# A streaming-encoder layer on one core: block products in another order, and weight tiles in two passes

## The edit

The first pair's (m = 0) products are taken in the order P1, P5, P2, P6, P3, P7, then P1 of the second pair, then P4 of the first. L12 and L22 of the first pair are split singly, and R21 is split ahead of R22 and T2. The slots and semaphore counts follow this, and so do the places of the steps on ScalarE and VectorE. A whole tile that isn't plain goes over k with the high weights first, and then over k with the low ones. One wait of ScalarE near the end is taken away.

```diff
-PRODUCTS = ((4, R11), (5, T1), (6, T2), (0, R22), (1, T3), (2, R21), (3, T4))
+PRODUCTS = {"P1": ("L11", R11), "P5": ("S1", T1), "P6": ("S2", T2), "P3": ("S4", R22), "P7": ("S3", T3),
+            "P2": ("L12", R21), "P4": ("L22", T4)}
+ORDER = [(0, p) for p in ("P1", "P5", "P2", "P6", "P3", "P7")] + [(1, "P1"), (0, "P4")] + \
+        [(1, p) for p in ("P5", "P6", "P3", "P7", "P2", "P4")] + \
+        [(m, p) for m in (2, 3) for p in ("P1", "P5", "P6", "P3", "P7", "P2", "P4")]
...
# TensorE
+        def add_low(b, k, pair):
+            hi, last = fo_tokens(k)[:, 0, :] if pair is fo else pair[:, 0, k, :], k == KT - 1
+            T_.matmul(gp[:, 2 * b, FROM:FROM + HALF], w_lo[:, b, k, :], hi[:, 0:HALF], start=False, stop=last,
+                      skip_group_check=True)
+            return T_.matmul(gp[:, 2 * b + 1, REST:REST + HALF], w_lo[:, b, k, :], hi[:, HALF:T], start=False, stop=last,
+                             skip_group_check=True)
...
         def products(n, b, pair, ready=None, start=0, k0=0, k1=KT, freed=None, plain=False, summed=None):
+            c = ordinal(n) if isinstance(n, int) else n
+            whole_tile = k0 == 0 and k1 == KT and not plain and not freed
             if k0 == 0:
-                pe.wait_ge(S["w_lo_done"], c + 1)
+                pe.wait_ge(S["w_hi_done" if whole_tile else "w_lo_done"], c + 1)
...
-                last = add_in(b, k, pair, plain)
+                last = add_in(b, k, pair, plain, not whole_tile)
...
+            if whole_tile:
+                pe.wait_ge(S["w_lo_done"], c + 1)
+                for k in range(KT):
+                    last = add_low(b, k, pair)
...
-            for m in range(4):
-                seven_products(q, m)
+            for m, p in ORDER:
+                block_product(q, m, p)
...
# in block_product, where a pair's P4 and the next P5 wait
+            elif p == "P5" and m:
+                pe.wait_ge(S["z_added"], outputs(q, m - 1, "Z12"))
+            elif p == "P4":
+                pe.wait_ge(S["z_added"], outputs(q, m, "Z22"))
...
# ScalarE, ff1
+                act.wait_ge(S["tmp_free"], N_FF + 16 * q + t - N_WA + 3)
+                AC(fo[:, 0, u, R21, :], rf[:, R21, :], ACT.Copy).then_inc(S["f_hi_done"], 1)
                 act.wait_ge(S["f_raw"], 12 * q + 3 * u + 2)
-                AC(fo[:, 0, u, R21:T2 + 1, :], rf[:, R21:T2 + 1, :], ACT.Copy).then_inc(S["f_hi_done"], 1)
+                AC(fo[:, 0, u, R22:T2 + 1, :], rf[:, R22:T2 + 1, :], ACT.Copy).then_inc(S["f_hi_done"], 1)
...
# ScalarE, the last eight tiles
-            if t == 0:
-                act.wait_ge(S["shift_done"], 2)
...
# VectorE, ff1
                     elif t == 6:
-                        op_lo(q, 0, 1)
-                        op_sums(q, 0, 1)
-                        op_sums(q, 0, 2)
-                        op_lo(q, 0, 2)
+                        op_lo(q, 0, "S1")
+                        s43_sums(q, 0)
+                        op_lo(q, 0, "L12", single=True)
...
                     f_sum(T3, R22, R12, "tmp_free", squared)
-                    f_sum(T4, R21, T2, "f_raw", 12 * q + 3 * u + 2).then_inc(S["f_raw"], 1)
+                    dve.wait_ge(S["f_hi_done"], 16 * q + 4 * u + 2)
+                    TT(fo[:, 1, u, R21, :], rf[:, R21, :], fo[:, 0, u, R21, :].bitcast(F32), ALU.subtract)\
+                        .then_inc(S["f_split"], 1)
...
-                    f_lo(q, t, R21, T2 + 1)
-                    dve.wait_ge(S["f_hi_done"], 12 * q + 3 * u + 3)
+                    f_lo(q, t, R22, T2 + 1)
+                    f_sum(T4, R21, T2, "f_raw", 12 * q + 3 * u + 2).then_inc(S["f_raw"], 1)
+                    if t == 7:
+                        op_lo(q, 0, "S4")
...
                     f_lo(q, t, T3, T4 + 1)
                     if t == 7:
-                        op_lo(q, 0, 3)
+                        op_lo(q, 0, "L22", single=True)
...
# VectorE, ff2
+                if m:
+                    op_lo(q, m, "S4" if m == 2 else "L12")
+                    dve.wait_ge(S["snapped"], 4 * i)
+                    add_residual(2 * m - 1, 1).then_inc(S["tmp_free"], 1)
                 if m < 3:
-                    dve.wait_ge(S["part_done"], 7 * i + 1)
-                    op_lo(q, m + 1, 0)
-                    op_sums(q, m + 1, 0)
+                    op_lo(q, m + 1, "L11")
+                    s12_sums(q, m + 1)
+                if m == 0:
+                    dve.wait_ge(S["snapped"], 4 * i + 1)
+                    z_add(q, m, "P2", alone, xp[:, 0, 0:HALF])
+                    s43_sums(q, m + 1)
                 dve.wait_ge(S["snapped"], 4 * i + 3)
-                z_add(i, 3, more, xp[:, 0, HALF:T])
+                z_add(q, m, "P3", more, xp[:, 0, HALF:T])
+                if m in (1, 2):
+                    s43_sums(q, m + 1)
                 if m < 3:
-                    op_sums(q, m + 1, 1)
-                z_add(i, 4, chain, xp[:, 1, HALF:T])
+                    op_lo(q, m + 1, "S1")
+                z_add(q, m, "P7", chain, xp[:, 1, HALF:T])
```

More of the change, by code:

```diff
@@ L57, with parts, operands, outputs @@
 TILE_ORDER = (0, 4, 1, 5, 2, 6, 3, 7)
-PRODUCTS = ((4, R11), (5, T1), (6, T2), (0, R22), (1, T3), (2, R21), (3, T4))
-BANK_C, BANK_A = 1, 3
+PRODUCTS = {"P1": ("L11", R11), "P5": ("S1", T1), "P6": ("S2", T2), "P3": ("S4", R22), "P7": ("S3", T3),
[3 more added lines that the diff above has]
+        [(m, p) for m in (2, 3) for p in ("P1", "P5", "P6", "P3", "P7", "P2", "P4")]
+BANK_C, BANK_A = 1, 3
+def parts(q, m, p):
+    return 28 * q + ORDER.index((m, p)) + 1
+def operands(q, m, name):
+    if m == 0:
+        return 17 * q + {"L11": 1, "S1": 2, "S2": 2, "L12": 3, "S4": 4, "S3": 4, "L22": 5}[name]
+    last = ("S4", "S3") if m == 2 else ("L12", "L22")
+    return 17 * q + 1 + 4 * m + (1 if name == "L11" else 2 if name in ("S1", "S2") else 4 if name in last else 3)
+def outputs(q, m, name):
+    return 12 * q + 3 * m + (("Z11", "Z12", "Z22") if m == 0 else ("Z12", "Z22", "Z11")).index(name) + 1
+def half_slots(m, name):
+    low = name in ("L12", "L22")
+    return (0 if low == (m < 2) else 2) + (name in ("L22", "S3"))
 def ordinal(n):
@@ L435, in ff_load @@
             if before >= N_FF and r >= 8 and q < 3:
-                sp.wait_ge(S["op_ready"], 4 * (pair_of(q, (r - 8) // 2) + 1))
+                m = (r - 8) // 2
+                sp.wait_ge(S["op_ready"], operands(q, m, "L22" if m != 2 else "S3"))
             else:
@@ L657, in fo_tokens, with add_in @@
             return fo[:, :, k % KH, at:at + 2, :].rearrange("p e o c -> p e (o c)")
-        def add_in(b, k, pair, plain=False):
+        def add_low(b, k, pair):
[4 more added lines that the diff above has]
+                             skip_group_check=True)
+        def add_in(b, k, pair, plain=False, with_low=True):
             if pair is fo:
@@ L680, in add_in @@
                       both_halves[:, :, CUT:T], start=first, stop=last)
-            T_.matmul(front[:, 0:HALF], w_lo[:, b, k, :], hi[:, 0:HALF], start=False, stop=last, skip_group_check=True)
-            return T_.matmul(back[:, REST:REST + HALF], w_lo[:, b, k, :], hi[:, HALF:T], start=False, stop=last,
-                             skip_group_check=True)
+            if not with_low:
+                return None
+            return add_low(b, k, pair)
         def products(n, b, pair, ready=None, start=0, k0=0, k1=KT, freed=None, plain=False, summed=None):
+            c = ordinal(n) if isinstance(n, int) else n
+            whole_tile = k0 == 0 and k1 == KT and not plain and not freed
             if k0 == 0:
-                c = ordinal(n) if isinstance(n, int) else n
-                pe.wait_ge(S["w_lo_done"], c + 1)
+                pe.wait_ge(S["w_hi_done" if whole_tile else "w_lo_done"], c + 1)
                 pe.wait_ge(S["bank_free"], c + 1)
@@ L1084, in _, with block_product @@
         slot_lo = w_lo[:, :, :, :].rearrange("p b (h k) n -> p (b h) k n", h=2)
-        def seven_products(q, m):
+        def block_product(q, m, p):
             i, n = pair_of(q, m), N_FF + 16 * q + 8 + 2 * m
[L1089 to L1113, removed]
-                else:
[L1115 to L1130, removed]
@@ new lines, in block_product @@
+            name, op = PRODUCTS[p]
+            out_bank = {"P5": BANK_C, "P3": BANK_C, "P2": BANK_A}.get(p, 2 * (m % 2))
+            pe.wait_ge(S["op_ready"], operands(q, m, name))
+            if p == "P1":
+                if m < 2:
+                    pe.wait_ge(S["bank_free"], ordinal(N_FF + 16 * q + 8) + 1 + m)
+                    pe.wait_ge(S["summed"], kept(N_FF + 16 * q + 8) + 1 + m)
+                else:
+                    pe.wait_ge(S["snapped"], 4 * (i - 1))
+            elif p == "P5" and m:
+                pe.wait_ge(S["z_added"], outputs(q, m - 1, "Z12"))
+            elif p == "P2" and m:
+                pe.wait_ge(S["z_added"], outputs(q, m - 1, "Z11"))
+            elif p == "P2":
+                pe.wait_ge(S["bank_free"], ordinal(n) + 2)
```

(256 more changed lines are left out.)

## The program it belongs to

```python
h  = rmsnorm(x) * (1 + sc1) + sh1
y, ... = token_mixer(h, ...)         # w_in, two mixers, w_a_out, w_b_out, w_o
x  = x + gt1 * y
hn = rmsnorm(x) * (1 + sc2) + sh2
x  = x + gt2 * (square(relu(hn @ w_ff1)) @ w_ff2)     # 1024 -> 4096 -> 1024
y  = rmsnorm(x) * (1 + scf) + shf    # shf, scf: rows from final_ada_w
```

## Where the time went without the edit

| | before |
|---|---|
| median of 3 runs | 1246.94 us (1243.59 to 1247.87) |
| the profiled execution | 1248.19 us, span 1246.4 us |
| TensorE busy | 1206.3 us (97%) |
| VectorE busy | 806.6 us (65%) |
| ScalarE busy | 473.5 us (38%) |
| mean granted TensorE clock | 0.981 |
| DMA | 135.46 MB, mean 109 GB/s |
| chain that ended last | TensorE 91%, VectorE 2%, DMA 2%, issue 2% |

### Profiler output for the unedited kernel

The page is one execution under the profiler, slowest core; times in us unless marked ns, Lnnn a source line. Parts: engine busy times, 40 slices in busy tenths (PEclk is TensorE's granted clock), DMA queues, the critical chain, the costliest instruction groups (busy, mean ns, idle before and its releaser), DMA issues.

```text
span 1246.4 us, 24815 instructions
## 1 busy us (share of the span) xinstructions
PE 1206.3 (97%) x10375; PEld 1151.1 (92%) x10375; DVE 806.6 (65%) x1231; ACT 473.5 (38%) x828; POOL 119.7 (10%) x282
## 2 busy tenths in 40 slices
PE   6999999999999999999999999999999899899987
PEld 3899999989999999989999999889999899899987
DVE  4686776445564554635959994577757767775444
ACT  3584443222232232315243333454434434443344
POOL 4111112102012020011100001000000000000020
PEclk8999999999999999999999999999899899899998
DMA  9732322212222122226855559312243232233412
GB/s 320 235 83 79 85 79 84 67 46 69 75 71 61 52 69 57 75 71 191 249 161 152 162 194 343 95 36 67 75 112 85 67 103 74 63 99 89 133 40 76
DMA packets 181568, 135.46 MB, mean 109 GB/s; under 512 B 4554, under 2 KB 168876, under 8 KB 180184
## 3 DMA queue, kind: packets, MB, share of 16 engines
q1 hardware_dynamic: 174228, 105.36, 29.3%
q0 software_dynamic: 6976, 28.48, 6.9%
q10 hardware_dynamic: 260, 0.10, 0.0%
HBM read 128.02 MB, written 5.90 MB: 107 GB/s over the span
## 4 chain that ended last, share of the span: by engine, by line
PE 91%; DVE 2%; DMA 2%; issue 2%; ACT 1%; SPq 1%; POOL 0%; POOLq 0%; DVEq 0%; ACTq 0%
PE gp L677 14%; PE gp L678 13%; PE gp L679 13%; PE gp L682 10%; PE gp L681 10%; PE gp L670 8%; PE gp L1125 4%; PE gp L1127 4%; PE gp L1128 4%; PE dp L918 2%; PE dp L928 1%; DMA ada_w<-in_ada_w 1%; PE dp L985 1%; PE dp L951 1%; PE dp L970 1%
## 5 line engine op out<-in xcount | busy, mean ns | idle before, releaser
L677 PE MATMUL gp<-a_pair,w_hi 128*128 128x384 f32 x832 | 291.6, 350 | 5.3 <-DVE w_lo L1718 3.3
L678 PE MATMUL gp<-a_pair,w_hi 128*128 128x384 f32 x832 | 281.1, 338 | 0.0
L679 PE MATMUL gp<-a_pair,w_hi 128*128 128x384 f32 x832 | 280.4, 337 | 0.0
L682 PE MATMUL gp<-a_pair,w_lo 128*128 128x288 f32 x832 | 246.2, 296 | 0.0
L681 PE MATMUL gp<-a_pair,w_lo 128*128 128x288 f32 x832 | 244.4, 294 | 0.0
L1718 DVE TENSOR_TENSOR w_lo<-w_raw,w_hi 128x1024 fp32r<-128x1024 f32 x136 | 167.6, 1232 | 55.3 <-ACT w_hi L1229 55.1
L677 PEld LDWEIGHTS gp<-a_pair,w_hi 128*128 128x128 f32 x832 | 156.4, 188 | 17.7 <-issue 7.2
L1383 ACT ACTIVATE xp<-gp 128x576 f32<-128x576 f32 x89 | 57.9, 651 | 288.1 <-PE gp L682 260.6
L678 PEld LDWEIGHTS gp<-a_pair,w_hi 128*128 128x128 f32 x832 | 157.0, 189 | 0.2 <-issue 0.2
L681 PEld LDWEIGHTS gp<-a_pair,w_lo 128*128 128x128 f32 x832 | 157.0, 189 | 0.0
L679 PEld LDWEIGHTS gp<-a_pair,w_hi 128*128 128x128 f32 x832 | 156.8, 188 | 0.0
(11 more groups left out here) (363 smaller groups left out, 2087.5 us busy)
## 6 DMA issues: line engine op xcount, KB each, us to landing
w_raw<-in_w_in SPq DMA_DIRECT2D x72, 512.0 KB, 3.8
w_raw<-in_w_ff SPq DMA_DIRECT2D x64, 512.0 KB, 4.2
ada_half<-in_ada_w POOLq DMA_DIRECT2D x32, 512.0 KB, 4.4
ada_w<-in_ada_w SPq DMA_DIRECT2D x16, 512.0 KB, 9.9
w_raw<-in_w_a_out SPq DMA_DIRECT2D x8, 512.0 KB, 4.7
w_raw<-in_w_b_out SPq DMA_DIRECT2D x8, 512.0 KB, 4.5
w_raw<-in_w_o SPq DMA_DIRECT2D x8, 512.0 KB, 5.6
fin_vu<-in_final_ada_w POOLq DMA_DIRECT2D x4, 1024.0 KB, 18.6
```

Source lines behind the costliest of these rows:

```text
L677: T_.matmul(front, w_hi[:, b, k, :], hi[:, 0:CUT], start=first, stop=False)
L678: T_.matmul(front, w_hi[:, b, k, :], lo[:, 0:CUT], start=False, stop=last)
L679: T_.matmul(both.rearrange("p (e c) -> p e c", e=2)[:, :, REST // 2:HALF], w_hi[:, b, k, :], both_halves[:, :, CUT:T], start=first, stop=last)
L682: return T_.matmul(back[:, REST:REST + HALF], w_lo[:, b, k, :], hi[:, HALF:T], start=False, stop=last, skip_group_check=True)
```

## Timing with the edit

New time over old: 0.9859, so faster.

| | before | after |
|---|---|---|
| median | 1246.76 us (1243.59 to 1247.87, 4 runs) | 1228.67 us (1228.25 to 1229.33, 4 runs) |
| ratio | | 0.9859 (95% interval 0.9841 to 0.9878), some 18 us less |
| span of the profiled execution | 1246.4 us | 1226.5 us |
| TensorE busy | 1206.3 us | 1195.0 us |
| mean granted TensorE clock | 0.981 | 0.994 |

What follows compares the result with a forecast made beforehand. The prediction took TensorE to bound the kernel, busy for 97% of the span. From 1246.9 us it took 13 for the order and 5 for the shift rows, added 1 for the two passes: 1230 us, range 1223 to 1241.

Steps and rivals of the forecast that it cites:

- TensorE's idle time and clock: Whole kernel: TensorE is busy for 97% of the span, so only its idle time and its clock can be gained.
- What ended the old gap: Third block product at three quarter starts: TensorE idles 3.6 to 4.2 us until VectorE writes T2's low half, about 977.3.
- R21 and T2 would come in time: Quarter starts: R21 ready just before 3.2 us and T2 before 4.8 us after the last tile, so the gap goes.
- a gap is paid twice: Quarter starts: idle time plus some 2.5 us at clock 0.50 behind it, about 6.3 us a gap, 19 us for three.
- VectorE's addition would be late by 2 us in each quarter: First pair's last product waits for VectorE to read its bank, some 2 us late in each quarter, 6 us left.
- Mostly without a clock fall: First pair's last product: the waits of some 2 us for VectorE would mostly not lower TensorE's clock.
- 13 us for the order: Three quarter starts: the new product order removes gaps worth 19 us and leaves 6 us of waits, 13 us gained.
- the new waits: First pair's last product in each quarter: waits for VectorE's late bank read, 6 us in all, set against the gain.
- 1 us lost to the two passes: Changed weight tiles: waits for low weights relax, but activations arriving one by one are taken faster, 1 us lost.
- 5 us for the shift rows: Near the end: removing the wait ends a 3.2 us gap and 1.7 us of lower clock behind it, about 5 us.
- That the crossed order would make TensorE wait 2 to 3 us in every pair, at worst: Block products: waits for VectorE's reads in every pair, clock falling each time, about 1254 us; chance of slower 0.05.

## Review

### Why the time came out as it was predicted, and which steps did not hold

The forecast was 1230 us, and 1228.67 was measured. The main cause of the gain is that the wait of 3.6 to 4.2 us at the third block product of each of the three quarters is gone, together with the half clock behind it. The new order, run alone, took 1236.24 us against 1245.39: 9.2 us of the 18. Dropping ScalarE's wait for the shift rows, alone, gave 4.5 us, and the two passes, alone, 4.1 us. The three add up to 17.8 us.

- **That TensorE's idle time and clock were all there was to gain: held.** The number of matmuls is the same, and TensorE is busy 11.3 us less at a mean granted clock of 0.994 against 0.981.
- **What ended the old gap: failed.** The prediction said that the third product waited for the low half of T2, an activation sum of the last tile, ready at about 977.3 us in the second quarter. It waited for ScalarE's copy of the first product's bank, which ended at 977.33 because it stood behind three splits in ScalarE's program. The row of VectorE from which 977.3 was read (1.73 us from 975.55) was two operations, and T2 was in the first, done at about 976.6. The proof is the kernel before with two of ScalarE's copies moved forward: with the old order of products and T2 no earlier, it took 1233.52 us against 1245.39, 11.9 us less. The new program lifts this hold in two ways: its third product opens a bank of its own and needs no copy, and the copy, which the fourth needs, stands further forward. Both are in the 9.2 us of the order alone, and no run separates them. In the Trainium skill, "PSUM — Partial Sum Buffer", section "Engine vs sequencer instructions", ScalarE's queue is called strictly first in, first out; the trace agrees, with a copy of a bank complete at about 972 that begins at 976.94, as soon as the splits in front of it are done. The Trainium skill's "Perfetto Trace Analysis", section "Identifying Dependency Chains", advises to read the semaphores that an instruction waits on. The profile named this releaser only as "issue" in all three quarters, so only the waits in the code, laid beside the rows, show it.
- **That R21 and T2 would come in time: held, with R21 later than said.** The prediction had R21 ready before 3.2 us and T2 before 4.8 us. Counted from the first product's start in the second quarter, their low halves were done at 3.8 and 4.5 us; R21's is read only at its product's fourth step, at 4.4 us, so TensorE did not stop. The prediction also took the 1.22 us subtraction at 977.19 for the one that stood ahead of the last tile's sums; that one began at 971.68 and took 1.23 us.
- **That a gap is paid twice: held, and the size was nearly right.** The prediction put the clock's share at 2.5 us a gap (23 matmuls in 5.6 us against 26 in 3.2 would give 2.8). With 24 matmuls whose results nobody reads filling each gap and the third product starting no earlier, the kernel took 1238.10 us against 1245.13: 7.0 us, 2.3 us a gap. The granted clock was 1.00 where it had been 0.50. The Trainium skill's "TensorE: Matmul & The Clock Gate", Part 1, says that the array's default is the lower clock and that activity releases it; the trace agrees with 0.50 behind the idle stretch and 1.00 behind the filled one.
- **That VectorE's addition would be late by 2 us in each quarter: held.** The waits are 1.4 to 2.0 us. With the addition put ahead of a 1.21 us split each is 1.1 us shorter, and the three quarters take 4.0 us less, 1.7 of it clock. **"Mostly without a clock fall" held too**: one of three in the profiled execution fell, to 0.70 over 5.6 us.
- **13 us for the order: too much.** It was 9.2 us (7.5 to 11.2). Old gaps and clock come to about 18.5 us (11.5 + 7.0). The term that was too small is the new waits, put down at 6 us: beside the 4.7 us for VectorE, the run with the order alone has 2.3 us of smaller ones for banks (six for VectorE, three for ScalarE), 7.0 in all. That would still leave 11.5 us; the two profiled executions differ by 10.6 us over the quarters, and the rest is not accounted for.
- **1 us lost to the two passes: wrong in sign.** They gave 4.1 us (2.9 to 6.2). The prediction held the tiles that wait for low weights to be mostly unchanged ones, but the dearest wait (2.44 us, ending at 828 us) was at one of the tiles that now go in two passes: they cut it to 1.18, and the clock, granted at 0.72 in the 6 us behind it before, stayed at 1.00. The loss that it feared is there, but small: 0.8 us, once, for low activations. How much of the gain in the quarters the passes cause is open.
- **5 us for the shift rows: held.** 4.5 us alone (3.4 to 6.7), and the last stretch is 5.2 us shorter in both the run alone and the kernel after.

- **That the crossed order would make TensorE wait 2 to 3 us in every pair, at worst: did not come.** Beside the three waits above, those for VectorE at the block products were 1.4 us in all, none over 0.2. The 1254 us given for it is 1230 and twelve waits of 2 us, without the falling clock that it names.

So the direction rests on causes that were right, the idle time and the clock; that the total came so near is luck in part, because an order overrated by some 4 us stood beside two passes underrated by some 5 us.

### What to carry to other kernels

When a busy engine stands still and the profile calls it "issue", list every semaphore the next instruction waits on and find the last of them on the other engines' timelines; a small copy that stands behind larger work in an in-order queue is easily missed. Moving such a copy can be worth as much as a new order of the main work: here two copies moved alone gave 11.9 us, and the new order 9.2 us. A row that merges several operations gives the end of the last one, so split it before using it as an arrival time.

### What the runs showed of the hardware that had not been expected

Waits of the same length left the clock in different states. In the kernel after, TensorE stood for 1.96 us in the second quarter, and its granted clock was then 0.70 over 5.6 us, with matmuls 0.24 us apart in place of 0.13 for 3.4 us. In the kernel with the new order alone it stood for 2.00 us at the same place, and the clock behind it was 1.00:

```profile
979.00:985.00 6.00, 5.05 (x36) 4.86 (x36) 4.95 (x9) 2.38 (x5) 0.00 (x0) 1.00 0.00 0
```

All three waits of 3.6 us and more between block products that were profiled in the kernel before were followed by a stretch at 0.50. So was the wait of 2.44 us that ends at 828 us there, while the three of 1.7 us in the kernel with the two copies moved left the clock at 1.00. So the cost of a wait of 2 us is not fixed: it is the wait, and in one of the two executions here 1.7 us more.
